# Attention steps, buffers of u, the last tile's banks and three casts moved in a hybrid encoder layer

## What was changed

The first dense tile begins at attention step 76 instead of 62, and each later one 72 steps on instead of 73, so the branch stage holds 14 steps more and tiles 0 to 6 hold 14 fewer (one each, and eight in tile 6). u has a buffer for each of six tiles, four of them in memory that later holds weights, and is loaded earlier. The last tile's products use all eight PSUM banks, the lowest five once attention's last output is copied, and the first tap of its convolution is done by ScalarE. The last three pieces' casts start in tile 0, and every cast before them comes up to three places later.

```diff
--- before.py
+++ after.py
@@ -225,8 +225,8 @@
         f, v = n // 2, n % 2
         e = L.fill(8 * mm, "up", t, f, v, after=ready)
         L.put(e + 0.1, "c1", t, n)
-        L.put(e + 0.3, "c2", t, n)
-        L.put(e + 1.95, "c3", t, n)
+        L.put(e + (0.3 if t < NT - 1 else 1.9), "c2", t, n)
+        L.put(e + (1.95 if t < NT - 1 else 2.0), "c3", t, n)
         if f % 4 == 3 or f == 21:
             L.put(e + 2.2, "ch", t, v, f // 4)
             if v:
@@ -257,8 +257,8 @@
     for i in range(16):
         t, hf = i // 2, i % 2
         b = 8.0 + step * i
-        if hf == 0 and t:
-            L.put(b - 19.0, "uld", t)
+        if hf == 0 and t > 1:
+            L.put(b - 32.0, "uld", t)
         L.put(b - 4.0, "fill", "V", t, hf, 0)
         L.put(b - 3.9, "fill", "V", t, hf, 1)
         for part in range(3):
@@ -355,9 +355,9 @@
     return out
 
 
-SPLIT = [62]
+SPLIT = [76]
 for _t in range(7):
-    SPLIT.append(SPLIT[-1] + 73)
+    SPLIT.append(SPLIT[-1] + 72)
 SPLIT[-1] = len(STEPS) + 3
 MEM_FROM = 100
 
@@ -420,7 +420,9 @@
         while setup and spent_on < (F - 9) * SETUP_US / (MEM_FROM - 13):
             spent_on += setup_us(SETUP[setup[0]])
             first.append(("set", setup.pop(0)))
-        if F % 12 == 8:
+        if F in (114, 118):
+            first.append(("uld", (F - 114) // 4))
+        if F % 12 == 8 and F < MEM_FROM - 8:
             first.append(("cast", casts.pop(0), ("pe_f", "ip", t, n)))
         if F > MEM_FROM + 1:
             while mem and (n_mem - len(mem)) * (16 * NT - 2 - MEM_FROM) <= n_mem * (F - MEM_FROM - 1):
@@ -431,7 +433,7 @@
     P.banks(first[done:], [0, 1, 2, 3, 4, 5, 6, 7])
 
     line, tail = branch_line()
-    second = [("uld", 0), ("meet", "in")] + merge(line, range(0, SPLIT[0]))
+    second = [("meet", "in")] + merge(line, range(0, SPLIT[0]))
     third = []
     for t in range(NT):
         third.append(("begin", t))
@@ -444,12 +446,18 @@
                 paced.append(("cast", casts.pop(0), ("dve_ssm", "rot") + u[1:3]))
         if u == ("fill", "V", 6, 1, 1):
             paced.append(("prefetch",))
+    spots = {("fill", "ga", 0, 1), ("fill", "ga", 0, 5), ("fill", "up", 0, 0, 0)}
     rest = paced + [("ssm",)]
     for u in third:
         rest.append(u)
+        if u in spots:
+            rest.append(("cast", casts.pop(0), ("pe_f",) + u[1:]))
     assert not casts, casts
     P.holder = {}
-    P.banks(rest, [5, 6, 7])
+    cut = rest.index(("begin", NT - 1))
+    P.banks(rest[:cut], [5, 6, 7])
+    P.holder.update({b: ("att",) for b in range(5)})
+    P.banks(rest[cut:], [0, 1, 2, 3, 4, 5, 6, 7])
     rest = first[done:] + rest
     first = first[:done]
 
@@ -684,7 +692,8 @@
     muR = sb("muR", [128, 4, NP], F32)[:]; muI = rq([128, 4, NP], F32)
 
     r2 = Region(work, 40 * KB, 76 * KB)
-    Ub = [r2([128, NP, 128], BF16) for _ in range(2)]
+    Ub = [r2([128, NP, 128], BF16) for _ in range(2)] + [carve(work, 4 * KB * i, [128, NP, 128], BF16) for i in range(4)]
+    Ub += Ub[0:2]
     osb = [r2([128, 4, TT], BF16), carve(work, 24 * KB, [128, 4, TT], BF16)]
     ygT = [r2([128, 4, TT], BF16), carve(work, 32 * KB, [128, 4, TT], BF16)]
     yg = r2([128, NP, 128], BF16)
@@ -799,6 +808,8 @@
         if key is None:
             return []
         k, *a = key
+        if k == "att":
+            return [("dve_oa", NT - 1, 3)]
         if k == "tr0":
             return [("dve_th", "0") + tuple(a)]
         if k == "ip":
@@ -880,12 +891,12 @@
                 mm.then_inc(*done)
             elif k == "V":
                 t, hf, im = a
-                for w in need("pe", ("u%d" % (t % 2), t, 3)):
+                for w in need("pe", ("u%d" % t, t, 3)):
                     pe.wait_ge(*w)
                 Ta, Tb = (BaI, BbI) if im else (BaR, BbR)
                 for j in range(8):
                     q = 8 * hf + j
-                    uv = Ub[t % 2][:, q, :].rearrange("p (c h) -> p h c", h=2)
+                    uv = Ub[t][:, q, :].rearrange("p (c h) -> p h c", h=2)
                     pe.matmul(o[:, 64 * j:64 * j + 64], lhsT=Ta[:, q, :], rhs=uv[:, 0, :], start=True, stop=False)
                     mm = pe.matmul(o[:, 64 * j:64 * j + 64], lhsT=Tb[:, q, :], rhs=uv[:, 1, :], start=False, stop=True)
                 mm.then_inc(*done)
@@ -897,10 +908,10 @@
                     q = 8 * hf + 4 * y + j
                     oq = o[:, 128 * j:128 * j + 128]
                     ov = oq.rearrange("p (c h) -> p h c", h=2)
-                    uv = Ub[t % 2][:, q, :].rearrange("p (c h) -> p h c", h=2)
+                    uv = Ub[t][:, q, :].rearrange("p (c h) -> p h c", h=2)
                     xr, xi = XsR[:, 4 * y + j, :], XsI[:, 4 * y + j, :]
-                    pe.matmul(oq, lhsT=G0[:, q, :], rhs=Ub[t % 2][:, q, :], start=True, stop=False, skip_group_check=True)
-                    pe.matmul(oq, lhsT=R0[:, q, :], rhs=Ub[t % 2][:, q, :], start=False, stop=False, skip_group_check=True)
+                    pe.matmul(oq, lhsT=G0[:, q, :], rhs=Ub[t][:, q, :], start=True, stop=False, skip_group_check=True)
+                    pe.matmul(oq, lhsT=R0[:, q, :], rhs=Ub[t][:, q, :], start=False, stop=False, skip_group_check=True)
                     pe.matmul(ov[:, 1, :], lhsT=G1[:, q, :], rhs=uv[:, 0, :], start=False, stop=False, skip_group_check=True)
                     pe.matmul(ov[:, 0, :], lhsT=CaR[:, q, :], rhs=xr, start=False, stop=False, skip_group_check=True)
                     pe.matmul(ov[:, 0, :], lhsT=CaI[:, q, :], rhs=xi, start=False, stop=True, skip_group_check=True)
@@ -1349,6 +1360,14 @@
                     x = act.activation(out=Pm[tb % 2][:, 2 * hp + hh, :], in_=bank("xs", t, tb, hp)[:, 256 * hh:256 * hh + 256], func=AF.Exp, scale=SC,
                                        bias=nmx[:, c:c + 1], accum_out=sm[:, c:c + 1])
                 x.then_inc(*up("act_xx", t, tb, hp))
+            elif k == "c1" and a[0] == NT - 1:
+                t, n = a
+                f, v = n // 2, n % 2
+                chunk = f + 22 * v
+                co = cg[(f // 4) % 2][:, f % 4, :] if v == 0 else cv[:, f % 8, :]
+                for w in need("act", ("pe_f", "up", t, f, v), ("pool_am", t, f - 8) if f >= 8 else None):
+                    act.wait_ge(*w)
+                act.activation(out=co, in_=bank("up", t, f, v), func=AF.Identity, scale=convw[:, 2, chunk:chunk + 1], bias=convb[:, chunk:chunk + 1]).then_inc(*up("act_c1", n))
             elif k == "ge4":
                 t, b = a
                 nf = min(4, 22 - 4 * b)
@@ -1631,6 +1650,8 @@
                     dve.tensor_tensor(out=f2(A1), in0=vre, in1=Cq, op=ALU.mult)
                     dve.tensor_tensor(out=f2(A2), in0=vim, in1=Sq, op=ALU.mult).then_inc(*up("dve_ssm", "a", t, hf))
                 elif part == 1:
+                    for w in need("dve", *([("st0", NT - 1, 2), ("st1", NT - 1, 3)] if i < 0 else [])):
+                        dve.wait_ge(*w)
                     dve.tensor_tensor(out=f2(XtR), in0=vim, in1=Cq, op=ALU.mult)
                     dve.tensor_tensor(out=f2(XtI), in0=vre, in1=Sq, op=ALU.mult).then_inc(*up("dve_ssm", "rot", t, hf))
                 else:
@@ -1769,12 +1790,14 @@
                 chunk = f + 22 * v
                 co = cg[(f // 4) % 2][:, f % 4, :] if v == 0 else cv[:, f % 8, :]
                 src = bank("up", t, f, v)
-                if k == "c1":
+                if k == "c1" and t == NT - 1:
+                    continue
+                elif k == "c1":
                     for w in need("dve", ("pe_f", "up", t, f, v), ("pool_am", t, f - 8) if f >= 8 else None):
                         dve.wait_ge(*w)
                     dve.tensor_scalar(out=co, in0=src, scalar1=convw[:, 2, chunk:chunk + 1], scalar2=convb[:, chunk:chunk + 1], op0=ALU.mult, op1=ALU.add).then_inc(*up("dve_ffn", "c1", t, n))
                 elif k == "c2":
-                    for w in need("dve", ("dve_ffn", "c1", t, n)):
+                    for w in need("dve", ("dve_ffn", "c1", t, n) if t < NT - 1 else ("act_c1", n)):
                         dve.wait_ge(*w)
                     dve.scalar_tensor_tensor(out=co[:, 1:TT], in0=src[:, 0:TT - 1], scalar=convw[:, 1, chunk:chunk + 1], in1=co[:, 1:TT], op0=ALU.mult, op1=ALU.add).then_inc(*up("dve_ffn", "c2", t, n))
                 elif k == "c3":
@@ -1914,11 +1937,11 @@
                 sp.dma_start(out=Vp[j][:, 0:n, :], in_=v_s[p][:, 0:n, :]).then_inc(*dma("kv%d" % j, t, p, 1))
             elif k == "uld":
                 t = a[0]
-                for w in need("sp", ("pe_f", "y", t - 2, 1, 1) if t >= 2 else ("dve_xn", "0", NT - 1, 3), ("st1", t, 3)):
+                for w in need("sp", ("dve_xn", "0", NT - 1, 3) if t < 2 else ("pe_f", "ip", NT - 1, 15) if t < 6 else ("pe_f", "y", t - 6, 1, 1), ("st1", t, 3)):
                     sp.wait_ge(*w)
                 src = u_s[t].rearrange("(q c) (j k) -> j c q k", c=32, j=4)
                 for j in range(4):
```

(4 more changed lines are left out.)

## What the kernel has to compute

```python
def reference(x, mem, ...):                       # x (8, 4096, 1024), mem (8, 256, 1024), float32
    h = rms_norm(x, norm_mix_pre)
    q, k, v, u, gate_logits = split(h @ w_in)     # 512, 512, 512, 512, 2048 columns
    gate_attn, gate_ssm = split(sigmoid(gate_logits + b_gate))
    o_attn = stick_breaking_attention(q, k, v)    # 8 heads x 64, strictly causal
    # A[t,s] = sigmoid(z_ts) * prod_{s<j<t} (1 - sigmoid(z_tj))
    o_ssm = s5_branch(u, ...)                     # diagonal complex recurrence, gelu, y * sigmoid(y @ w_glu + b_glu)
    merged = gate_attn * (o_attn @ w_branch_attn) + gate_ssm * (o_ssm @ w_branch_ssm)
    x = x + rms_norm(merged @ w_out, norm_mix_post)
    xa = memory_cross_attention(rms_norm(x), rms_norm(mem), ...)   # 4 heads x 256
    x = x + rms_norm(xa, norm_xa_post)
    up = rms_norm(x) @ w_up                       # 5632 columns
    up = causal_depthwise_conv(up, conv_w) + conv_b   # width 3
    gate, val = split(up)
    return x + rms_norm((gelu(gate) * val) @ w_down, norm_ffn_post)
```

## The kernel as it stood

| | |
|---|---|
| time, median of 3 (lowest, highest) | 3606.61 us (3603.67, 3979.1) |
| profiled execution's own time | 3602.69 us |
| its span, slowest core | 3601.1 us |
| spans of the 8 cores | 3568.7 to 3601.1 us |
| mean granted TensorE clock | 0.944 to 0.951 |
| busy share TensorE, VectorE, ScalarE, GpSimd | 85%, 63%, 67%, 7% |
| TensorE busy, the four attention lines (L1086, L1100, L1103, L1113) | 221.5 + 343.8 + 321.1 + 230.4 = 1116.8 us |
| ScalarE busy, the three attention lines (L1255, L1262, L1270) | 547.9 + 566.2 + 548.1 = 1662.2 us, 2.89 us a step |
| halo copy on VectorE (L1784) | 154 ns each |

### Its profile

How to read it: one execution, slowest core, us unless ns; L and a number is a source line. 1 busy time by engine, 2 the same in 40 slices (tenths; PEclk the granted TensorE clock), 3 DMA queues, 4 the chain that set the end, 5 groups by cost and what they waited for, 6 DMA issues and landing times.

```text
span 3601.1 us, 54825 instructions; the slowest of 8 cores (3568.7 to 3601.1 us)
## 1 busy us (share of the span) xinstructions
PE 3063.9 (85%) x16243; PEld 1352.9 (38%) x16243; DVE 2282.2 (63%) x4129; ACT 2421.2 (67%) x3308; POOL 256.5 (7%) x260
## 2 busy tenths in 40 slices
PE   5896667578889898989898989988998899888778
PEld 2453344333333333333333333333333333333333
DVE  4772367536883688368836883688368736784586
ACT  4453467668767877786778777877787778766411
POOL 1000000000020002000200020002000200010011
PEclk9998878789999999999999999999999999999899
DMA  8889765634434333433334433442433333223333
GB/s 219 180 181 240 173 112 100 138 121 144 114 95 135 129 107 101 144 126 104 110 122 131 112 109 121 134 117 80 158 118 100 109 120 132 74 83 114 119 106 100
DMA packets 481687, 453.01 MB, mean 126 GB/s; under 512 B 48456, under 2 KB 450008, under 8 KB 478296
## 3 DMA queue, kind: packets, MB, share of 16 engines
q1 hardware_dynamic: 457488, 423.16, 39.1%
q0 software_dynamic: 23744, 26.32, 5.8%
q10 hardware_dynamic: 168, 0.04, 0.0%
HBM read 416.95 MB, written 80.74 MB: 138 GB/s over the span
## 4 chain that ended last, share of the span: by engine, by line
PE 56%; ACT 16%; issue 12%; DMA 6%; DVE 6%; SPq 3%; ACTq 0%; DVEq 0%; POOL 0%; POOLq 0%
PE pp L1017 12%; PE pp L1028 8%; PE pp L1100 6%; PE pp L1103 5%; PE pp L964 4%; ACT att_mem L1262 4%; PE pp L1113 3%; PE pp L1086 3%; ACT att_mem L1255 3%; PE pp L995 3%; PE pp L879 2%; PE pp L973 2%; PE pp L981 2%; SPq L1932 2%; PE pp L1009 1%
## 5 line engine op out<-in xcount | busy, mean ns | idle before, releaser
L1255 ACT ACTIVATE att_mem<-pp 128x1024 bf16<-128x1024 f32 (+2 forms) x576 | 547.9, 951 | 568.6 <-PE pp L1086 375.2
L1017 PE MATMUL pp<-work 128*128 128x512 bf16 x2816 | 666.3, 388 | 12.0 <-DVE work L1785 9.6
L1270 ACT ACTIVATE att_mem<-pp 128x1024 bf16<-128x1024 f32 (+2 forms) x576 | 548.1, 952 | 57.3 <-PE pp L1103 54.0
L1262 ACT ACTIVATE att_mem<-att_mem 128x1024 bf16<-128x1024 bf16 (+2 forms) x576 | 566.2, 983 | 0.3
L1611 DVE TENSOR_TENSOR att_mem<-att_mem 128x1024 bf16<-128x1024 bf16 (+3 forms) x512 | 344.5, 673 | 318.2 <-ACT att_mem L1262 315.6
L1100 PE MATMUL pp<-att_mem,ntri 128*128 128x512 bf16 (+3 forms) x1152 | 343.8, 382 | 108.1 <-ACT att_mem L1262 106.8
L1017 PEld LDWEIGHTS pp<-work 128*128 128x128 bf16 x2816 | 277.7, 100 | 368.3 <-issue 69.4
L1843 POOL TENSOR_TENSOR work<-work 128x512 bf16<-128x512 f32 x176 | 218.2, 1270 | 2640.2 <-ACT work L1357 2376.8
L1113 PE MATMUL pp<-att_mem 128*64 128x512 bf16 (+3 forms) x1152 | 230.4, 394 | 148.4 <-ACT att_mem L1270 143.4
L1775 DVE TENSOR_SCALAR work<-pp,cols 128x512 f32<-128x512 f32 x352 | 283.9, 807 | 97.0 <-PE pp L1017 94.0
L1028 PE MATMUL pp<-work 128*128 128x512 bf16 x1408 | 328.8, 387 | 3.3 <-POOL work L1843 3.3
(11 more groups left out here) (249 smaller groups left out, 4013.2 us busy)
## 6 DMA issues: line engine op xcount, KB each, us to landing
work<-up_bf SPq DMA_DIRECT2D x176, 512.0 KB, 5.3
work<-x SPq DMA_DIRECT2D x64, 512.0 KB, 5.2
work<-w_in_bf SPq DMA_DIRECT2D x32, 1024.0 KB, 7.5
work<-down_bf SPq DMA_DIRECT2D x32, 1024.0 KB, 5.3
work<-w_out_bf SPq DMA_DIRECT2D x16, 1024.0 KB, 6.9
work<-xq_bf SPq DMA_DIRECT2D x16, 1024.0 KB, 6.5
work<-xo_bf SPq DMA_DIRECT2D x16, 1024.0 KB, 6.2
out<-work SPq DMA_DIRECT2D x32, 512.0 KB, 4.8
```

Of the source, the lines that this page charges most:

```text
L1017: mm = pe.matmul(o, lhsT=wv[:, kc, (f % 2) * 128:(f % 2 + 1) * 128], rhs=hT[:, kc, :], start=(kc == 0), stop=(kc == 7))
L1255: act.activation(out=e_sb[n % 2][:, :, c0:TT], in_=pz[:, :, c0:TT], func=AF.Exp).then_inc(*up("act_e", n))
L1262: act.activation(out=sp_sb[n % 2][:, :, c0:TT], in_=e_sb[n % 2][:, :, c0:TT], func=AF.Ln, bias=1.0).then_inc(*up("act_sp", n))
L1270: act.activation(out=w_sb[n % 2][:, :, c0:TT], in_=pz[:, :, c0:TT], func=AF.Exp).then_inc(*up("act_w", n))
```

## Forecast, written ahead of the run

Bounds: not TensorE before the dense tiles, late u loads in the branch stage; TensorE in dense tiles, VectorE in the last up-projection. Gains of 27, 30, 25, 4 and 8 make 94 us, 86 trusted: 3520 us, between 3475 and 3570.

## Measured

The kernel now needs 1.7% more time.

The changed kernel takes 3663.11 us (median of 4, 3653.62 to 3685.77) against 3607.6 us before: 1.0167 times as long, 95% interval 1.0105 to 1.0228. It is slower, by 1.0 to 2.3%, where 3520 us was forecast, and lies outside the range.

A forecast was written before the change was run, and what follows sets the result against it.

The forecast's parts named there:

- projection stage (three casts later): End of the projection stage, DMA share 0.95 and TensorE busy 71%: three casts leaving it gain 8 us.
- branch stage (u early, 14 more steps): Branch stage: with u there early it takes 305 us, 30 less, although it holds more steps.
- tiles 0 to 6 (14 steps fewer): Dense tiles: 14 fewer attention steps at 1.94 us of TensorE each gain 27 us.
- last tile (first tap, banks): Last tile: first tap on ScalarE makes TensorE the up-projection's limit, 25 us; eight banks elsewhere in the tile, 4 us.
- The way to the other side: Branch stage held by serial state chain and SyncE's stores, 40 us more ScalarE; down weights 30 us later; near 3610 us.

## Afterwards

### Why the prediction was wrong

The measured outcome, 55 us slower, has one main cause: each tile began 72 instead of 73 attention steps after the last, and that changed the order in which attention is merged with the tile's other work. With 73 in place of 72 and nothing else altered the kernel took 3545.99 us instead of 3663.11 us. The new split alone, put on the old kernel, lengthened it to 3733.18 us.

Tiles 1 to 5 lost 86 us by it, and 82 of them in two stretches. In the up-projection, 44 us longer, the MLP's gelu, 1.92 us with a 1.28 us table load on each side, now stood on ScalarE right in front of an attention step's logarithm, three times in the up-projection of a tile instead of never. TensorE waited 2.8 to 3.8 us for that logarithm three times in each of tiles 0 to 5; behind such a wait it worked for 3.3 us at a granted clock of 0.50. With the gelus moved behind the logarithms, all 72 steps kept, the kernel took 3560.85 us. That edit gave 68 us in this stretch of tiles 1 to 5, more than the 44 us lost. So the 102 us between the two times are not all a loss undone: with 72 steps and every gelu behind a logarithm TensorE waited 1.9 us or more only twice in the up-projection of tile 3, and five times in the old kernel. The stretch from the output projection to the up-projection, 38 us longer, did not answer to the gelu. Putting the first product of the cross-attention scores behind the next attention step, as in the old kernel, gave 16 us of it; the cause of the other 22 us stays open, beyond that they are not there with a pitch of 73 (476 against 504 us, and 466 before).

What the steps of the prediction were, and what was measured, in us (minus is a gain):

| part | forecast | core 7 | median of the cores |
|---|---|---|---|
| projection stage (three casts later) | -8 | -32 | -30 |
| branch stage (u early, 14 more steps) | -30 | +8 | +17 |
| tiles 0 to 6 (14 steps fewer) | -27 | +87 | +90 |
| last tile (first tap, banks) | -29 | -16 | -10 |

- **Taking 14 steps out of the dense tiles was put at 27 us gained, 1.94 us of TensorE for each.** This is the step that failed. It priced a step by its busy time and took the rest of a tile as unchanged. Tiles 1 to 5 lost one step each and grew from 1800.5 to 1886.9 us together, tile 0 by 21 us; only tile 6, which lost eight, shrank by 20 us. In tile 3's up-projection the 10 us more are 7 us of TensorE busy time (118.13 to 125.01 us) for slightly fewer recorded matmuls, at a granted clock of 0.93 instead of 0.98, and 3 us of idle time.
- **The way to the other side was placed in the branch stage, held by its own serial chain and by SyncE, and in late down weights, ending near 3610 us.** It put 40 us of ScalarE's work on the branch stage, which did grow, by 17 us in the median of the cores. It did not reach the main loss: the order of units inside the tiles was not named as a risk at all. Tile 0's 21 us are not the late casts' either, as with the casts put back it took 410.6 us, and 409.3 us with them late.
- **The branch stage was to fall from 335 to 305 us with 14 more steps, since the loads of u would be gone from its chain.** They are no longer among the chain's longest pieces, but the stage took 349.9 us in the median of the cores (350.8 us on core 7). With the old 62 steps it took 322.3 us, so even these did not bring it to 305. Early u, with whatever the later casts add, is worth 11 us there at 62 steps (333.2 to 322.3 us) and 22 us at 76 (371.5 to 349.9 us), and 14 more steps cost 26 us with u early, while ScalarE's busy time on core 7 rose by 33 us of the 40 forecast. The term was overrated by about 45 us. With an unchanged pitch, 76 and 62 steps end within 6 us of each other (3545.99 and 3540.14 us), so moving work there gained nothing to be seen.
- **Three casts out of the DMA-bound end of the projection stage: 8 us.** The direction was right and the size far off. With the casts put back, that stage ended at 421.8 instead of 378.0 us and the kernel took 3708.47 us, 45 us more. It is some 33 us if one takes off the 8 us by which the same stage ended later, with nothing changed in it, in another kernel that ran at that time.
- **The last tile: 25 us from the first tap on ScalarE, 4 us from the banks.** The up-projection did become TensorE's: 93.9 to 78.2 us, 16 us. Its length before had been taken as 108 us, by 44 times the 2.45 us that VectorE's four durations add up to; but a chunk followed the last after 2.10 us, which is 92 us for 44. The down-projection behind it took 53.9 instead of 48.0 us, with one wait of 6.1 us for GpSimd's product. The banks show no clear gain: the stretch from the output projection to the up-projection took 75 us before and 76 us after in the median of the cores, and 79.2 and 73.3 us on core 7. The tap took 0.774 us on ScalarE, near the 0.69 us assumed.

With the old split put back, the other parts gave 67 us (3540.14 us). That equals the 67 us that the forecast holds without its 27 us for the steps, but by chance: the forecast counted 14 more steps in the branch stage, which that kernel does not have, the casts' term was far too small, and the last tile's and the branch stage's too large.

### What to carry to other kernels

Where several in-order engines walk one merged plan, changing how many items are merged moves the places of all of them, and the question is which long instruction now stands ahead of one that the bottleneck engine waits for. Before moving work between such stages, compare each engine's order in a repeating stretch, not only its busy time: here the places of a 4.5 us gelu, moved at two to four points in each of seven tiles, were worth 102 us of 3663. A trace of one core can mislead where the cores differ: the branch stage grew by 8 us on the core shown and by 17 us in the median of the eight. Three bulk transfers that nothing needed soon were worth 33 to 44 us when they left a stretch in which the DMA share was already 0.95.

### What the runs showed of the hardware that was not expected

- A wait of TensorE of 3.51 us cost more than itself: the 3.3 us behind it ran at a granted clock of 0.50. Waits of 2.2 us were followed by the lower clock in some places (at 2120 us, after the change) and not in others (at 2101 us, before it).
- With one attention step fewer, TensorE was busy 8.8 us longer in tile 3 (325.79 to 334.63 us), so a longer busy time is no proof of more work.
- VectorE's recorded durations overlap: 0.81, 0.74, 0.74 and 0.15 us for a chunk that took 2.10 us from start to start, so their sum is too long an estimate of the engine's time.
- In the end of the projection stage, with three casts fewer in it, the core moved 269 instead of 228 GB/s while the DMA share fell from 0.95 to 0.91, and the granted clock rose from 0.86 to 0.99.
